# Head norm's variance from two rounded parts of the square, with the norm's steps further apart

### What does this kernel compute?

```python
def head_group_norm(y, w, b):
    mu = jnp.mean(y, axis=-1, keepdims=True)
    var = jnp.mean(jnp.square(y - mu), axis=-1, keepdims=True)
    yn = (y - mu) * lax.rsqrt(var + GN_EPS)
    ...
def rwkv7_time_mix(...):
    ...
    y = wkv7_scan(rh, heads(decay), kh, vh, kk, kk * ah)
    y = head_group_norm(y, lnx_w.astype(f32), lnx_b.astype(f32))
    bonus = (jnp.sum(rh * kh * r_k.astype(f32), axis=-1, keepdims=True) * vh)
    y = (y + bonus.reshape(bsz, t, D_INNER)) * jax.nn.silu(g.astype(f32))
    return y.astype(h.dtype) @ w_out, v_first
```

### What was edited?

`head_mean` is rounded to fp32r (single-pass matmul operands). The square of the centred tile is taken twice by ScalarE: into fp32 (`acc`, called `ysq`) and into fp32r (`var_hi`). VectorE subtracts the second from the first and writes the difference over the first, as fp32r (`var_lo`). TensorE sums both parts into one bank, in two matmuls. The norm's TensorE steps are 1, 6, 8 and 13 in place of 1, 3, 5 and 7, ScalarE's are 2, 7, 9 and 14 in place of 2, 4, 6 and 8, and VectorE's subtractions are at 4 and 11. VectorE's loop gets one more turn for them. In the last turn the last four tiles of x are turned at steps 14 to 17 in place of 4 to 7.

```diff
-        acc, _, _ = place("acc", [P, T], F32)
+        acc, acc_at, _ = place("acc", [P, T], F32)
+        var_lo, _, _ = place("var_lo", [P, T], F32R, acc_at)
...
+        var_hi, _, _ = place("var_hi", [P, T], F32R, hT_at + 4 * DK * T)
...
-        head_mean = over("head_mean", [P, P])
+        head_mean = over("head_mean", [P, P], F32R)
...
                 else:
-                    pe.wait_ge(R["y_squared"], 2 * q + a + 1)
-                    mm(bank[4][:], head_mean[:], ysq[:], start=True, stop=True).then_inc(R["var_summed"], 1)
+                    pe.wait_ge(R["y_sq_lo"], 2 * q + a + 1)
+                    mm(bank[4][:], head_mean[:], var_lo[:], start=True, stop=False)
+                    mm(bank[4][:], head_mean[:], var_hi[:], start=False, stop=True).then_inc(R["var_summed"], 1)
...
-                    if when(t - 2, PAIRS) and s in (1, 3, 5, 7):
-                        norm_sum(t - 2, s // 4, s % 4 == 3)
-                    if t == PAIRS + 1 and s < DK:
-                        x_back_turned(s)
+                    if when(t - 2, PAIRS) and s in (1, 6, 8, 13):
+                        norm_sum(t - 2, s // 8, s in (6, 13))
+                    if t == PAIRS + 1 and (s < 4 or 14 <= s < 18):
+                        x_back_turned(s if s < 4 else s - 10)
...
-                        if s in (2, 6):
-                            a = s // 6
+                        if s in (2, 9):
+                            a = s // 9
                             act.wait_ge(R["centered"], 2 * q + a + 1)
                             if q:
                                 act.wait_ge(R["y_finished"], 2 * q - 1 + a)
                             o(copy(yc[a], bank[4][:]))
                             A(ysq[:], yc[a], ACT.Square).then_inc(R["y_squared"], 1)
-                        if s in (4, 8):
-                            a = s // 8
+                            A(var_hi[:], yc[a], ACT.Square).then_inc(R["y_sq_hi"], 1)
+                        if s in (7, 14):
+                            a = s // 14
                             act.wait_ge(R["var_summed"], 2 * q + a + 1)
                             o(A(yr[a][:], bank[4][:], ACT.Ln, bias=eps[:, 1:2]))
                             A(yr[a][:], yr[a][:], ACT.Exp, scale=-0.5).then_inc(R["y_rstd_made"], 1)
...
-            for t in range(PAIRS + 1):
+            for t in range(PAIRS + 2):
                 b = t % 2
                 for s in range(3 * NCH):
                     if when(t - 1, PAIRS):
                         recurrence_evac(dve, 0, t - 1, s // 3, s % 3)
+                    if when(t - 2, PAIRS) and s in (4, 11):
+                        dve.wait_ge(R["y_squared"], 2 * (t - 2) + s // 11 + 1)
+                        dve.wait_ge(R["y_sq_hi"], 2 * (t - 2) + s // 11 + 1)
+                        TT(var_lo[:], acc[:], var_hi[:].bitcast(F32), ALU.subtract).then_inc(R["y_sq_lo"], 1)
```

More of the change, by code:

```diff
@@ L432, in program @@
             "e_summed", "t_summed", "rhs_summed", "u_summed", "s_summed", "y_summed", "y_bank_read", "centered",
-            "y_squared", "var_summed", "y_rstd_made", "y_finished")}
+            "y_squared", "y_sq_hi", "y_sq_lo", "var_summed", "y_rstd_made", "y_finished")}
         for n in ("e_copied", "inverse_made", "state_zeroed", "front_loaded", "back_loaded", "rhs_copied", "u_copied",
@@ L1368, in _ @@
             o(gt.tensor_scalar(head_mean[:], head_ones[:], 1.0 / C, 0.0, ALU.mult, ALU.add))
-            gt.tensor_tensor(center[:], ident[:], head_mean[:], ALU.subtract).then_inc(s_const, 1)
+            gt.tensor_tensor(center[:], ident[:], head_mean[:].bitcast(F32), ALU.subtract).then_inc(s_const, 1)
             gp.wait_ge(s_spill, SPILL_MIX + SPILL_TILE * CI)
```

### What did one profiled run look like?

How to read it: one execution, slowest core, us unless ns; L and a number is a source line. 1 busy time by engine, 2 the same in 40 slices (tenths; PEclk the granted TensorE clock), 3 DMA queues, 4 the chain that set the end, 5 groups by cost and what they waited for, 6 DMA issues and landing times.

```text
span 2168.7 us, 43299 instructions
## 1 busy us (share of the span) xinstructions
PE 2037.3 (94%) x16796; PEld 1637.6 (76%) x16796; DVE 1416.9 (65%) x2265; ACT 1002.9 (46%) x1765; POOL 169.6 (8%) x183
## 2 busy tenths in 40 slices
PE   5999999978888896999999999999999999999998
PEld 4877777767777774788888888878667877887876
DVE  7778888866666663455563655699776765445355
ACT  6656666635665664233222322442666244334233
POOL 5120000002332223000000000000000000000000
PEclk9999999989999999999999999999999999999999
DMA  4445555643333311333333333333112323323322
GB/s 121 120 138 176 173 169 168 187 106 73 92 85 91 81 33 59 90 94 94 100 87 105 89 97 95 93 93 97 40 49 78 97 65 90 97 87 97 97 82 83
DMA packets 395950, 215.17 MB, mean 99 GB/s; under 512 B 85136, under 2 KB 374312, under 8 KB 395816
## 3 DMA queue, kind: packets, MB, share of 16 engines
q1 hardware_dynamic: 395608, 213.18, 34.2%
q10 hardware_dynamic: 208, 0.06, 0.0%
HBM read 181.68 MB, written 31.52 MB: 98 GB/s over the span
## 4 chain that ended last, share of the span: by engine, by line
PE 82%; DVE 8%; ACT 4%; issue 3%; DMA 1%; SPq 1%; POOL 0%; DVEq 0%; ACTq 0%
PE bank L1737 22%; PE bank L1739 22%; PE bank L1738 22%; PE bank L574 3%; PE bank L551 1%; PE bank L582 1%; DVE w_lo L1993 1%; PE bank L483 1%; PE bank L497 1%; PE bank L954 1%; PE bank L525 1%; DVE dconv L2282 1%; ACT inv L726 1%; PE bank L563 1%; PE bank L504 1%
## 5 line engine op out<-in xcount | busy, mean ns | idle before, releaser
L1737 PE MATMUL bank<-xl,w_hi 128*128 128x512 f32 x1712 | 682.4, 399 | 20.4 <-DVE w_lo L1993 7.2
L1738 PE MATMUL bank<-xl,w_lo 128*128 128x512 f32 x1712 | 669.6, 391 | 0.0
L1739 PE MATMUL bank<-xl,w_hi 128*128 128x512 f32 x1712 | 669.6, 391 | 0.0
L1389 ACT ACTIVATE w_hi<-w_raw 128x1024 fp32r<-128x1024 f32 x280 | 294.4, 1052 | 359.4 <-PE bank L1739 358.6
L1993 DVE TENSOR_TENSOR w_lo<-w_raw,w_hi 128x1024 fp32r<-128x1024 f32 x280 | 343.1, 1225 | 118.6 <-ACT w_hi L1389 112.5
L1737 PEld LDWEIGHTS bank<-xl,w_hi 128*128 128x128 f32 x1712 | 322.8, 189 | 117.1 <-issue 35.4
L1739 PEld LDWEIGHTS bank<-xl,w_hi 128*128 128x128 f32 x1712 | 322.9, 189 | 68.7
L1738 PEld LDWEIGHTS bank<-xl,w_lo 128*128 128x128 f32 x1712 | 323.2, 189 | 66.9 <-issue 2.6
L1737 PE MATMUL bank<-xh,w_hi 128*128 128x512 f32 x448 | 183.9, 411 | 16.5 <-DVE xh L1998 12.1
L1739 PE MATMUL bank<-xh,w_hi 128*128 128x512 f32 x448 | 176.0, 393 | 0.0
L1738 PE MATMUL bank<-xh,w_lo 128*128 128x512 f32 x448 | 175.6, 392 | 0.0
(11 more groups left out here) (368 smaller groups left out, 2945.8 us busy)
## 6 DMA issues: line engine op xcount, KB each, us to landing
w_raw<-in_a_w_in SPq DMA_DIRECT2D x64, 512.0 KB, 4.2
w_raw<-in_b_w_in SPq DMA_DIRECT2D x64, 512.0 KB, 4.0
w_raw<-in_w_ffn_up SPq DMA_DIRECT2D x44, 512.0 KB, 3.8
w_raw<-in_w_in SPq DMA_DIRECT2D x36, 512.0 KB, 3.7
w_raw<-in_a_w_out SPq DMA_DIRECT2D x16, 512.0 KB, 4.1
w_raw<-in_b_w_out SPq DMA_DIRECT2D x16, 512.0 KB, 4.1
w_raw<-in_w_ffn_down SPq DMA_DIRECT2D x16, 512.0 KB, 4.1
d_g<-sq SPq DMA_DIRECT2D x16, 256.0 KB, 2.3
```

Source lines behind the costliest of these rows:

```text
L1389: A(w_hi[0:rows, slot, 0:nkb, 0:ncol], w_raw[0:rows, slot, 0:nkb, 0:ncol], ACT.Copy).then_inc(s_hi, 1)
L1737: mm(outp, wh, xlo, start=start, stop=False)
L1738: mm(outp, wl, xhi, start=False, stop=False)
L1739: return mm(outp, wh, xhi, start=False, stop=stop)
```

### How fast was the old version?

| | |
|---|---|
| time, median of 3 runs | 2170.43 us (2168.56 to 2172.94) |
| profiled execution, its time | 2170.37 us |
| its span | 2168.7 us, 43299 instructions |
| PE busy | 2037.3 us (94%) |
| PEld busy | 1637.6 us (76%) |
| DVE busy | 1416.9 us (65%) |
| ACT busy | 1002.9 us (46%) |
| POOL busy | 169.6 us (8%) |
| PE L656, `head_mean` x `acc`, 128x512 fp32, 32 passes for 16 sums | 592/594/697 ns (min/median/max) |
| PE L1738, a pass of 128x512 fp32r, 1712 of them | 391 ns in the mean |
| ACT L787, Square, 128x512, 16 of them | 629/630/631 ns |
| recurrence, 567 to 609 us: PE, DVE, ACT busy | 36.38, 28.03, 24.97 of 42.00 us |

### Faster or slower?

The edit cost 1.3% of the run time.

The changed kernel took 2198.51 us (median of 4 runs, 2197.22 to 2201.34) against 2170.39 us for the kernel before (2168.56 to 2172.94): 28.1 us slower, a ratio of 1.0132 with a 95% interval of 1.0119 to 1.0144. The forecast was 2189 us, range 2175 to 2203.

What follows compares the result with a forecast made beforehand. The prediction took the recurrence to be bound by TensorE's program order. Its terms, -5 + 16 + 10 = +21 us, or +19 with some waits hidden, gave 2189 us, range 2175 to 2203.

Steps and rivals of the forecast that it cites:

- TensorE's program order bounds the stretch: Recurrence, about 490 to 862 us: a wait of one TensorE step is passed on, since no other work can overtake it.
- 5 us recovered from cheaper passes and vanished waits: Recurrence: fp32r passes save at most 0.6 us for each of 16 sums, two moved sums leave waits; estimated 5 us gain.
- About 1 us more a turn at step 8: Each of six turns: centring waits for a reciprocal root made behind the last transposes' copies; about 1 us.
- 1.7 us a turn of new wait at step 11: Each of six turns: ScalarE's step-9 centred copy and both squares delay the state copy TensorE needs; about 1.7 us.
- The sum of the six turns, 16 us: Six turns of the recurrence, each with 2.7 us of new waits at steps 8 and 11: 16 us lost.
- The end of the recurrence, 10 us: Last turn: x lands 7.3 us later, VectorE's low halves start some 3 us later still; 10 us, less little slack.
- The 2 us taken off for hidden waits: Whole kernel: some of the new waits are hidden, so the summed loss of +21 us becomes +19.
- The other side: Recurrence: squares and copies fall into ScalarE's waits, load delay partly hidden, cheaper passes win; 2163 us, faster 0.10.

### Why the direction and the range held, and which steps missed

**The cause.** The change made the kernel 28.1 us slower because its new order put two results late that TensorE waits for, and because TensorE worked at half clock for longer; the work that was added is small. In each of six turns the reciprocal root of the first tile is made behind the copies of the last transposes, and the second tile's centring waits 2.26 us for it at step 8. Over these turns TensorE's idle time went from 35.6 to 47.0 us and its busy time from 252.4 to 257.1 us, with a granted clock of 0.96 for 1.00. In the last-but-one turn the second tile's norm ends six steps later, and the load of x, queued behind it, starts at 864.6 us in place of 839.1 us. With the root one step earlier and x loaded ahead of that wait, and all else of the change kept, the kernel took 2178.66 us against 2172.54 us before: 22.0 of 28.1 us were gone. With the new steps and the old arithmetic it still lost 27.7 us. The clock's part was not changed by itself in any run.

**"TensorE's program order bounds the stretch, so that a wait of one step is passed on to all that follow": held in part.** A wait moved what follows, except where idle time of TensorE's own lay behind it or came in its place.

**5 us recovered from cheaper passes and vanished waits: the work came, the time did not.** A pair of fp32r passes takes 0.66 us (591.54 to 592.20) for 0.95 us of two fp32 passes, 3.5 us for the twelve sums of six turns and 4.6 us for all sixteen. (The forecast allowed at most 0.6 us a sum; the durations that it cites give 0.41 us, and 0.29 us was measured.) With the root made one step earlier, and the clock at 0.99, TensorE's busy time in the six turns was indeed 248.9 us for 252.4 us before. But idle time ate it. The norm's matmuls had stood in front of products that wait for ScalarE's copies of the transposes; with them moved away, TensorE idled in their place, 1.5 us a turn for 0.2 us. The second tile's sum went from step 7 to step 13 and only changed its place. The forecast had named that idle time and still counted the move as gain.

**About 1 us more a turn at step 8, where centring waits for the reciprocal root: right place, less than half the size, and the clock left out.** The wait is 2.26 us, and the head of the turn, from its first products to the first inverse at step 9, grew from 19.5 to 21.9 us in the mean. It took 21.1 us in two turns, 22.5 or 22.6 us in three and 21.7 us in one. The difference is a fall of TensorE's clock from 2.4 to 1.2 GHz behind the wait; in the 21.7 us turn over half of the slow stretch lies behind the first inverse. That fall was not in the forecast at all. Half of the 3.4 us at half clock would be 1.7 us, an estimate; the turns show 1.4 to 1.5 us. The Trainium skill, "TensorE: Matmul & The Clock Gate", section Terms, prices throttled time at one minus the clock's ratio, so a half; by that rule the trace agrees within 0.3 us. The Trainium skill, "TensorE: Matmul & The Clock Gate", section Part 1: The HAM clock gate, says that a busy TensorE gets the full clock and an idle one loses it. That is the order here in four of the six turns; in the other two the same wait left the clock at 1.00. With the root made one step earlier the six turns were 8.4 us shorter, all of it busy time: the wait was gone, but as much other idle time came in its place (46.9 us in all, for 47.0 us), and what was won goes with the clock, 0.99 for 0.96.

**1.7 us a turn of new wait at step 11, for a state copy behind the second tile's squares: the wait came, the loss mostly did not.** The squares on ScalarE held the state copy back, and TensorE waited 1.5 us a turn. But the stretch from the first to the last inverse grew by 0.35 us only (25.4 to 25.8). It held idle time of TensorE that the profile puts down to "issue", 21.7 us in five turns before and 9.6 us after: the new wait took its place. With the two squares moved out of the way, the wait fell from 7.6 to 0.9 us in five turns, the issue idle rose by 4.0 us, and the stretch stayed at 25.9 us, of which up to 0.5 us may be a clock that was at half for longer in that run.

**The sum of the six turns, 16 us: the number came by luck, from wrong parts.** They lost 16.1 us. The step-11 term of 10 us was nearly all absorbed, as the stretch that holds it grew by 2.1 us in six turns. The heads, for which 6 us were forecast, grew by 14 us: 1.5 us a turn at full clock, and about 5 us in all by the clock. By engine time, 11.4 us are idle and 4.7 us busy time; the cheaper passes alone would have made the busy time 3.5 us shorter, so the clock cost about 8 us, an estimate.

**The end of the recurrence, 10 us for the late load of x and the later copies behind it: right in mechanism, low, and again without the clock.** The load of x started 8.9 us later than the six turns alone explain (7.3 forecast). VectorE's low halves of x came 5.3 us later behind x's landing (3 forecast). Two causes show in it. The copies of x stand behind both subtractions, and the norm's chain, which runs twice, has a second square and a subtraction more. And TensorE's granted clock in this turn was 0.66, for 0.85 before. With the two parts and the old steps, which leave this turn's order nearly the same, it was 0.90, and the turn took 16.6 us and not 20.1 us (13.9 us before). So about 3.5 of its 6.2 us go with the clock; why the clock was lower was not found. The projection's start came 14.8 us later than the turns explain, and 3.9 us of it were given back by the end. With x loaded earlier and the rest kept, the kernel lost 15.0 us and not 28.1 us.

**The total.** 2189 us was forecast for 2198.51 us, 19 us of loss for 28.1 us. The step left out is the clock, by the estimates above about 8 us in the six turns and 3.5 us in the last one. The 2 us taken off for hidden waits were too few, as most of the step-11 wait was hidden; misses on both sides partly cancel.

**The other side.** The forecast's way to a faster kernel was that the new squares and copies fall into waits that ScalarE had anyway. They did not, since TensorE waited for the copy behind them; what hid that wait was TensorE's own idle time, and it was not enough.

**The parts are not free.** With the old steps and the two parts the kernel lost 18.2 us: VectorE's subtraction, in its list ahead of copies that TensorE needs, made the head 21.8 us long as well, and the granted clock of the six turns was 0.94, the lowest of all runs. So undoing one half of the change alone did not show what the other half costs: each half gives nearly the whole loss of the head.

**Left open.** 6.1 us stay with x loaded earlier and the root one step earlier. The last turn is as long as with the full change in that profile (20.1 us from x to the projection, for 13.9 us before), at a granted clock of 0.64, and the stretch from the first to the last inverse is 1.2 us a turn longer; which of them weighs how much was not tried. The ten times of that kernel part into 2176 to 2179 us at a mean granted clock of 0.980 to 0.984, and 2185 to 2188 us at 0.975 to 0.977. What makes the clock fall in one execution and one turn and not in another stays open.

### What carries over to other kernels?

Moving a step apart "to give it time" also moves everything that hangs on its end: list who waits for that end, the DMA queues too, and price each of them. A matmul taken out of a place where its engine waits for another engine saves nothing there. A wait of two microseconds can cost next to nothing, when idle time of the same engine lies shortly behind or comes in its place, and it can still be dear, when the clock falls behind it. So compare idle time, busy time and granted clock of the bounding engine over the same stretch, before a loss is put down to a wait.

### What did the runs show of the hardware?

- The clock fell in four turns and not in two behind the same wait of 2.26 us (granted clock 0.50 for 3.4 us at a time). With the full change there were seven such stretches in the six turns, and none before. With the root earlier there were two in that time, none of them in the head. It also falls without that wait: with the two parts and the old steps, where no idle time of TensorE was over 1.8 us, the six turns' granted clock was 0.94. With x loaded earlier and the root one step earlier, executions of one kernel took 2176 to 2179 us at a mean granted clock of 0.980 to 0.984, and 2185 to 2188 us at 0.975 to 0.977.
- TensorE's idle time under "issue" shrinks when it waits elsewhere: 21.7 us in five turns before, 9.6 us after, 13.6 us with the step-11 wait taken out again, 14.8 us with the step-8 wait taken out. What supplies it was not found.
- A second fp32r pass of 512 columns started 0.34 us behind the first, and the next matmul 0.32 us behind that, at full clock (591.54, 591.88 and 592.20 us); in the projections, passes start 0.23 us apart (869.39 and 869.62 us before).
